# A decoder layer on eight cores: the order of the first two token tiles, their loads and the weight conversions

### Which function is being tuned?

```python
def token_mixer(x, ...):
    p = jnp.einsum("bsd,dc->bsc", x, w_in)
    b_a, c_a, v_a, val_b, gate_b, g_a, g_b = jnp.split(p, splits, axis=-1)
    y_a = b_a * causal_depthwise_conv(c_a * v_a, conv_a_w)            # 3 taps
    y_a = jnp.einsum("bsc,cd->bsd", y_a, w_out_a)
    u = val_b * jax.nn.sigmoid(gate_b)                                # the GLU
    u = causal_depthwise_conv(u, conv_b_w) + conv_b_bias              # 31 taps
    u = jax.nn.silu(layernorm(u, ln_b_gamma, ln_b_beta))
    y_b = jnp.einsum("bsc,cd->bsd", u, w_out_b)
    merged = jax.nn.sigmoid(g_a) * y_a + jax.nn.sigmoid(g_b) * y_b
    return jnp.einsum("bsd,de->bse", merged, w_o)

x = layernorm(alpha * x + token_mixer(x, ...), ...)
x = layernorm(alpha * x + jnp.square(relu(x @ w_up)) @ w_down, ...)
```

### What was edited?

The GLU runs in pairs (tile, weight block): tiles 0 and 1 of the order go through blocks 0 and 1 in turn, then tile 0 finishes blocks 2 and 3, then tile 1; tiles 2 to 7 go as before. The first tile and the first block are loaded in quarters, the second tile and the second block in halves, with the second tile ahead of the second block. The first conversion is issued behind the second tile, three at once there; the others follow two, two, two and one to a tile.

```diff
+GLU_PAIRS = [(0, 0), (1, 0), (0, 1), (1, 1), (0, 2), (0, 3), (1, 2), (1, 3)]
+GLU_PAIRS += [(k, m) for k in range(2, 8) for m in range(4)]
+GLU_AT = {(k, 2 * m + j): 2 * n + j for n, (k, m) in enumerate(GLU_PAIRS) for j in range(2)}
...
     do("prologue")
-    do("convert", A0)
-    for k in range(8):
-        if k == 0:
-            do("first_pair")
-        for j in range(2 if k == 0 else 0, 8):
-            do("glu", k, j)
+    for k, m in GLU_PAIRS:
+        do("glu_pair", k, m)
+        for j in (2 * m, 2 * m + 1):
...
+        if m < 3:
+            continue
         if k + 2 < 8:
             do("x_load_first", k + 2)
-            for blk in ((A0 + 1, A0 + 2), (A0 + 3, A0 + 4), (A0 + 5, S30), (S30 + 1,), (S30 + 2,), (S30 + 3,))[k]:
+        if k < 6:
+            for blk in ((), (A0, A0 + 1, A0 + 2), (A0 + 3, A0 + 4), (A0 + 5, S30), (S30 + 1, S30 + 2),
+                        (S30 + 3,))[k]:
                 do("convert", blk)
...
+            def glu_pair(k, m):
+                x = xbf[k % 2]
+                landed = [((xb_in[k % 2], 16 * (k // 2 + 1)), (glu_w_in[m], 16))]
+                if (k, m) == (0, 0):
+                    landed = [((first_in[q], 32),) for q in range(3)] + landed
+                elif (k, m) == (1, 0):
+                    landed = [((first_in[0], 48),)] + landed
+                elif (k, m) == (0, 1):
+                    landed = [((first_in[1], 48),)] + landed
+                n, step = GLU_AT[k, 2 * m], 8 // len(landed)
+                if len(landed) > 1:
+                    b = {(j, which): bank(("val", "gate")[which], n + j) for j in range(2) for which in range(2)}
+                    for p, waits in enumerate(landed):
+                        for sem_, value in waits:
+                            w.wait_ge(sem_, value)
+                        for j in range(2):
+                            for which, done in ((0, val_mm), (1, gate_mm)):
+                                mm = sums(b[j, which][:, :], [(wB(2 * m + j, kc, which), x[:, kc, :])
+                                                              for kc in range(p * step, p * step + step)],
+                                          start=p == 0, stop=p == len(landed) - 1)
...
             def prologue():
-                e.dma_start(out=xbf[0][:, 0:4, :], in_=xblk[2, :, 0:4, :]).then_inc(x0a_in, 16)
-                e.dma_start(out=hB[0][:, 0:2048], in_=wblk[0, :, 0:2048]).then_inc(w0a_in, 16)
-                e.dma_start(out=xbf[0][:, 4:8, :], in_=xblk[2, :, 4:8, :]).then_inc(xb_in[0], 16)
-                e.dma_start(out=hB[0][:, 2048:4096], in_=wblk[0, :, 2048:4096]).then_inc(glu_w_in[0], 16)
-                for m in range(1, 4):
+                for q in range(4):
+                    x_done, w_done = (first_in[q], first_in[q]) if q < 3 else (xb_in[0], glu_w_in[0])
+                    c, o = slice(2 * q, 2 * q + 2), slice(1024 * q, 1024 * q + 1024)
+                    e.dma_start(out=xbf[0][:, c, :], in_=xblk[FO[0], :, c, :]).then_inc(x_done, 16)
+                    e.dma_start(out=hB[0][:, o], in_=wblk[0, :, o]).then_inc(w_done, 16)
+                w.wait_ge(first_in[0], 32)
+                e.dma_start(out=xbf[1][:, 0:4, :], in_=xblk[FO[1], :, 0:4, :]).then_inc(first_in[0], 16)
+                e.dma_start(out=xbf[1][:, 4:8, :], in_=xblk[FO[1], :, 4:8, :]).then_inc(xb_in[1], 16)
+                w.wait_ge(first_in[1], 32)
+                e.dma_start(out=hB[1][:, 0:2048], in_=wblk[1, :, 0:2048]).then_inc(first_in[1], 16)
+                e.dma_start(out=hB[1][:, 2048:4096], in_=wblk[1, :, 2048:4096]).then_inc(glu_w_in[1], 16)
+                for m in range(2, 4):
                     e.dma_start(out=hB[m], in_=wblk[m]).then_inc(glu_w_in[m], 16)
-                e.dma_start(out=xbf[1][:], in_=xblk[3]).then_inc(xb_in[1], 16)
...
             def x_load_first(k):
-                w.wait_ge(gate_mm, 8 * (k - 1))
+                w.wait_ge(gate_mm, GLU_AT[k - 2, 7] + 1)
```

More of the change, by code:

```diff
@@ L359, in build_nc @@
         xh_in = sem("x_halo_in")
-        x0a_in, w0a_in = sem("x0_first_half_in"), sem("w0_first_half_in")
         glu_w_in = wct[0:4]
+        first_in = sems("first_quarters_in", 2) + [wct[4]]
         xf_in = sems("x_again_in", 8)
@@ L394, in build_nc @@
         uses = []
-        count_ld, count_ct, times = [0] * NS, [16 * (k < 4) for k in range(NS)], {}
+        count_ld, count_ct, times = [0] * NS, [16, 16, 16, 16, 32], {}
         for n, (blk, i, half) in enumerate(weight_uses()):
@@ L441, in stored_u0 @@
         def stored_u0(tile, j):
-            m = 8 * FO.index(tile) + j
+            m = GLU_AT[FO.index(tile), j]
             return u0_out[m % 24], 16 * (m // 24 + 1)
@@ L547, in use_weights @@
                 slot[0] = uses[n].slot
[L549 to L558, removed]
+            def glu_pair(k, m):
[18 more added lines that the diff above has]
+                                          start=p == 0, stop=p == len(landed) - 1)
+                                if p == len(landed) - 1:
+                                    mm.then_inc(done, 1)
+                    return
+                for sem_, value in landed[0]:
+                    w.wait_ge(sem_, value)
@@ L559, in first_pair @@
                 for j in range(2):
                     for which, done in ((0, val_mm), (1, gate_mm)):
[L561 to L571, removed]
+                        b = bank(("val", "gate")[which], n + j)
@@ L573, in glu_halo @@
+                        sums(b[:, :], [(wB(2 * m + j, kc, which), x[:, kc, :]) for kc in range(8)]).then_inc(done, 1)
             def glu_halo(j):
@@ L695, in down_half @@
                 sums(b[:, 0:H], pairs[20:], start=False).then_inc(half_mm, 1)
-            walk(dict(use_weights=use_weights, first_pair=first_pair, glu=glu, glu_halo=glu_halo, conv=conv,
+            walk(dict(use_weights=use_weights, glu_pair=glu_pair, glu_halo=glu_halo, conv=conv,
                       lnc_stats=lnc_stats, ln1_stats=ln1_stats, ln2_stats=ln2_stats, half_stats=half_stats,
@@ L724, in glu @@
             def glu(k, j):
-                m = 8 * k + j
+                m = GLU_AT[k, j]
                 w.wait_ge(gate_mm, m + 1)
@@ L729, in glu, with glu_pair @@
                              scale=0.5).then_inc(glu_tanh, 1)
-            def first_pair():
-                glu(0, 0)
-                glu(0, 1)
+            def glu_pair(k, m):
+                glu(k, 2 * m)
+                glu(k, 2 * m + 1)
             def glu_halo(j):
@@ L889, in end @@
                     w.wait_ge(y_out[e_], 16 * LAST + 32)
-            walk(dict(glu=glu, first_pair=first_pair, glu_halo=glu_halo, conv=conv, conv_sums=conv_sums,
+            walk(dict(glu_pair=glu_pair, glu_halo=glu_halo, conv=conv, conv_sums=conv_sums,
                       lnc_stats=lnc_stats, ln1_stats=ln1_stats, ln2_stats=ln2_stats, lnc_out=lnc_out,
@@ L1162, in half_scale @@
                                 op=ALU.mult).then_inc(half_tail, 1)
-            walk(dict(prologue=prologue, glu=glu, first_pair=first_pair, glu_halo=glu_halo, conv_sums=conv_sums,
+            walk(dict(prologue=prologue, glu_pair=glu_pair, glu_halo=glu_halo, conv_sums=conv_sums,
                       late_taps=late_taps, lnc_stats=lnc_stats, ln1_stats=ln1_stats, ln2_stats=ln2_stats, s1a=s1a,
@@ L1298, in glu, with glu_pair @@
             def glu(k, j):
-                m, i = 8 * k + j, FO[k]
+                m, i = GLU_AT[k, j], FO[k]
                 w.wait_ge(glu_mul, m + 1)
                 e.dma_start(out=u0d[j, :, HL + i * T:HL + (i + 1) * T], in_=ust[m % 24]).then_inc(u0_out[m % 24], 16)
-            def first_pair():
-                glu(0, 0)
-                glu(0, 1)
+            def glu_pair(k, m):
+                glu(k, 2 * m)
+                glu(k, 2 * m + 1)
             def glu_halo(j):
@@ L1360, in half_out @@
                 e.dma_start(out=yblk[LAST, :, e_, c], in_=u[:, e_, c]).then_inc(y_out[e_], 16)
-            walk(dict(prologue=prologue, glu=glu, first_pair=first_pair, glu_halo=glu_halo, spread=spread,
+            walk(dict(prologue=prologue, glu_pair=glu_pair, glu_halo=glu_halo, spread=spread,
                       late_taps_load=late_taps_load, weights_ahead=weights_ahead, use_weights=use_weights,
```

### What does the profiler show before the change?

How to read it: one execution, slowest core, us unless ns; L and a number is a source line. 1 busy time by engine, 2 the same in 40 slices (tenths; PEclk the granted TensorE clock), 3 DMA queues, 4 the chain that set the end, 5 groups by cost and what they waited for, 6 DMA issues and landing times.

```text
span 2197.5 us, 33837 instructions; the slowest of 8 cores (2182.9 to 2197.5 us)
## 1 busy us (share of the span) xinstructions
PE 2137.8 (97%) x11570; PEld 978.4 (45%) x11570; DVE 1068.7 (49%) x1453; ACT 908.1 (41%) x1442; POOL 645.8 (29%) x542
## 2 busy tenths in 40 slices
PE   6999999999999989999999999999999999999997
PEld 2444444434444434444444444444444444444456
DVE  2111363822356023733568547853686366753604
ACT  1111232454335614464335533563346334652473
POOL 1000040504424043504432234404450444130232
PEclk9999999999999999999999999999999999999999
DMA  9997759899767996667866556565657555545466
GB/s 151 140 148 141 195 148 215 215 202 177 219 216 164 214 224 207 200 188 166 252 214 191 174 193 214 179 186 181 202 172 214 184 178 185 177 149 180 148 217 204
DMA packets 114889, 413.40 MB, mean 188 GB/s; under 512 B 14624, under 2 KB 61984, under 8 KB 74784
## 3 DMA queue, kind: packets, MB, share of 16 engines
q1 hardware_dynamic: 90576, 310.49, 45.5%
q0 software_dynamic: 13776, 81.86, 22.4%
q10 hardware_dynamic: 10368, 18.88, 2.3%
HBM read 432.15 MB, written 58.79 MB: 223 GB/s over the span
## 4 chain that ended last, share of the span: by engine, by line
PE 78%; DMA 12%; DVE 4%; issue 2%; ACT 2%; POOL 1%; SPq 0%; ACTq 0%; DVEq 0%; POOLq 0%
PE ps L542 74%; DMA wbf<-wsl 6%; PE ps L590 4%; DMA wsl<-wblk 3%; DVE sgt L1025 1%; DMA h<-wblk 1%; ACT tA L849 1%; DMA u0d<-cvb 1%; DMA wsl<-wbf 1%; POOL u L1233 0%; POOL u L1230 0%; PE ps L600 0%; SPq L1323 0%; DVE cvb L1012 0%; DVE sgt L1021 0%
## 5 line engine op out<-in xcount | busy, mean ns | idle before, releaser
L542 PE MATMUL ps<-xbf,wsl 128*128 128x512 bf16 x2624 | 585.3, 380 | 5.4 <-DVE apre L1033 3.1
L542 PE MATMUL ps<-bx,wsl 128*128 128x512 bf16 x2560 | 572.5, 380 | 6.2 <-DMA wsl<-wblk 4.4
L542 PE MATMUL ps<-h,wsl 128*128 128x512 bf16 (+1 forms) x2752 | 550.3, 362 | 10.5 <-DMA wsl<-wblk 9.8
L542 PEld LDWEIGHTS ps<-h,wsl 128*128 128x128 bf16 x2752 | 270.5, 98 | 286.6 <-issue 21.0
L542 PEld LDWEIGHTS ps<-xbf,wsl 128*128 128x128 bf16 x2624 | 253.9, 98 | 316.7 <-issue 18.0
L542 PEld LDWEIGHTS ps<-bx,wsl 128*128 128x128 bf16 x2560 | 248.2, 98 | 316.9 <-issue 24.9
L542 PE MATMUL ps<-xbf,h 128*128 128x512 bf16 x1024 | 226.9, 383 | 18.5 <-DMA h<-wblk 18.5
L977 DVE SCALAR_TENSOR_TENSOR u<-un,cwn_s,u 128x512 f32<-128x512 bf16 x224 | 195.9, 874 | 40.3 <-ACT u L747 20.0
L1230 POOL TENSOR_TENSOR u<-u,mu 128x512 f32<-128x512 f32 x64 | 91.0, 1422 | 415.4 <-ACT mu L764 415.2
L849 ACT ACTIVATE tA<-ps 128x512 f32<-128x512 f32 x256 | 151.5, 592 | 119.8 <-PE ps L542 94.5
L1042 DVE TENSOR_TENSOR tA<-ps,tA 128x512 f32<-128x512 f32 x128 | 86.7, 688 | 211.9 <-PE ps L542 178.9
(11 more groups left out here) (101 smaller groups left out, 1661.5 us busy)
## 6 DMA issues: line engine op xcount, KB each, us to landing
wsl<-wbf SPq DMA_DIRECT2D x226, 1024.0 KB, 5.7
wsl<-wblk POOLq DMA_DIRECT2D x38, 1024.0 KB, 15.7
rep<-u0d SPq DMA_DIRECT2D x256, 135.0 KB, 4.0
wbf<-wsl SPq DMA_DIRECT2D x22, 1024.0 KB, 19.4
yblk<-res ACTq DMA_DIRECT2D x56, 256.0 KB, 5.5
xbf<-xblk POOLq DMA_DIRECT2D x13, 1024.0 KB, 12.9
wbf<-wblk POOLq DMA_DIRECT2D x10, 1024.0 KB, 25.0
xft<-xblk POOLq DMA_DIRECT2D x32, 256.0 KB, 7.1
```

The source lines that it names most:

```text
L542: m = e.matmul(out, lhsT=l, rhs=r, start=start and k == 0, stop=stop and k == len(pairs) - 1)
```

### What were the times without the change?

| | before |
|---|---|
| median of 3 runs | 2196.04 us (2195.95 to 2196.9) |
| the profiled execution: its time, its span | 2199.04 us, 2197.5 us |
| cores of the profiled execution | 2182.9 to 2197.5 us |
| TensorE busy | 2137.8 us (97%) |
| granted TensorE clock, mean | 0.990 to 0.995 of full speed |
| chain of waits: PE, DMA | 78%, 12% of the span |
| PE idle on `h<-wblk`, 0 to 420 us | 18.5 us in 3 waits |
| PE idle on `rep<-u0d`, 0 to 420 us | 3.9 us in 1 wait |
| first conversion issued | 6.58 us |
| last conversion issued | 189.41 us |

### What happened to the run time?

The kernel now needs 0.67% more time.

Slower. The changed kernel took 2209.36 and 2210.76 us, against 2192.49 to 2196.9 us before: 1.0067 times the time before (95% interval 1.0046 to 1.0089). Executions in which one die ran longer at a lower granted clock are left out, here two (2352 and 2366 us, at 0.91 to 0.93) and in the experiments likewise.

The account below looks back on a forecast made before the run. At the start TensorE was taken as bound first by arriving data, then by its matmuls. Pairing saves 3.0 us, late conversions cost about 1 us, net 2 us: 2194.0 us, between 2190.0 and 2199.0 us.

Parts of the forecast that it names:

- no measurable change: Whole kernel: time within 0.2% of before, chance 0.65; faster by over 0.2% had 0.2, slower 0.15.
- the start: GLU projections, first 190 us: pairing tiles ends three block products at about 38.6 instead of 41.6 us, 3.0 us saved.
- the old pace of loading: First weight and tile loads: 7.37 us per 1 MB block, so transfers complete at 20.40, 27.77 and 35.14 us.
- the size of the backlog: At the halo store: conversions displaced from about 7 to 73 us delay its landing, costing TensorE about 1 us.
- the slack that it named: DMA engines, full until 150 us before, had slack only near 180 us, at a share of 0.44.
- The forecast's way to slower: At the halo store: displaced conversions still in line, landing slips by 10 us, time 2203 us; slower had chance 0.15.
- the 3.0 us are off the path: GLU start: the 3.0 us gain shortens the path, as blocks 2 and 3 arrive (42.5, 49.9) before wanted (45.5, 52.4).

### Why was the prediction wrong?

The forecast was 2194 us, between 2190 and 2199, with no measurable change as the likeliest; the change cost 0.67% (2209.4 and 2210.8 us).

**The main cause** is the late start of the conversions. The kernel before with nothing but that took 2218 and 2226 us, against 2200 to 2210 us on its chip; the changed kernel with the conversions put back took 1.0006 times the time before (0.9989 to 1.0022). In the changed kernel all ten conversions are squeezed between 75 and 212 us (the last is issued at 185.71 us and lands 26.2 us later). From 90 to 195 us the software DMA queue never runs dry (236 packets against 237 of the stores from 180 to 195 us, still one for one), the stores of the GLU products get 0.44 MB out from 150 to 180 us where it was 2.11 before, and SyncE reaches the store of the halo (the 32 columns of GLU products ahead of the core's first token) at 215.64 instead of 193.87 us. TensorE then waits 17.4 us instead of 3.9 for the spread that reads it. Holding back two conversions until after the spread took that wait to at most 2.7 us and the time to 1.0004 of before (0.9992 to 1.0017).

**Right: the start.** The forecast took 3.0 us off it, by tiles in pairs at the old pace of loading, with the second block in at 35.14 us and three block products done at 38.6. The second block landed at about 35.2 us, and three products were done at about 38.6: of their 96 matmuls 72 were left at 22.84 us, at 0.219 us each. Only the first tile and block came later than it had them, at 22.70 instead of 20.40 us. TensorE's waits for weights fell by 3.0 us on the slowest core (18.5 to 15.5), and the last load of `x` of the GLU phase was issued 2.4 us sooner in the median core (185.1 against 187.5). No run took the pairs and the finer loads apart; the first wait, which the loads in quarters shorten, fell by 1.26 us.

**Wrong: the size of the backlog.** The forecast saw the DMA engines idle for some 14 us, the work done later, and the halo's landing as the place where a backlog is paid in full, and put it at "about 1 us"; it measured 13.5. The 1 us does not come out of the forecast's own figures: 14 us of work against the slack that it named, 180 to 190 us at a share of 0.44 and so 5.6 us, leaves some 8 us. The idle time was 16 us from 50 to 75 us alone. And the slack did more than hold spare engine time: whenever the software queue ran dry, the piled-up stores left, 2.11 MB from 150 to 180 us before against 0.44 MB after. Taking it away delays the whole line of stores ahead of the halo's, not just the bytes displaced; that this is what lifts 8 us to 13.5 is argued, not measured. The forecast's way to slower, at a chance of 0.15 (the halo landing 10 us late, 2203 us), is the nearest to what came, but it came larger and by another path: the halo's store was not long in landing (4.52 instead of 15.23 us) but 21.8 us late in being issued. The spread went out some 11 us later (220.24 against 209.17 us), while TensorE was ready for it 3.7 us sooner (207.7 against 211.4 us).

**Wrong in part: that the 3.0 us are off the path.** In the changed kernel they end where TensorE meets the halo. With the conversions early, the first spread goes out at 203.7 to 209.7 us with the pairs and at 203.7 to 209.2 without; TensorE gets there sooner and waits longer. With the last two conversions held as well, no core waits for the spread. The slowest core's time, the metric here, is still 0.9996 of before with the pairs and 0.9998 without, and a longer wait for reloaded weights near 420 us stands in place of the spread's (median 7.3 and 10.2 us, against 2.3). But the mean span of the eight cores, over ten and eight executions, is 2191.6 us with the pairs and 2193.6 without (2.0 us less, 95% interval 1.0 to 2.9), as in the kernel before (2193.6). So some 2 of the 3 us do come through once the halo is out of the way. Where the third goes was not tried.

### What carries over to other kernels?

Where two DMA queues share the engines, look at what each gets in the stretch before a deadline, not at the engines' share alone: here a queue of big packets that never ran dry starved one of small packets, and everything in line there was late, while the share was 1.01 in both kernels from 100 to 150 us. Filling an idle stretch of the DMA engines with work is worth as much as the slack that it leaves later, so background copies belong at the start, or behind the transfer that TensorE will wait for. A gain at the start only reaches the end if the next thing waited for is set by TensorE and not by a DMA queue.

### What did the runs show of the hardware?

With both queues backed up, the DMA engines of the changed kernel sent packets one for one: 463 to 464 from 90 to 120 us, 501 to 502 from 120 to 150, 481 to 479 from 150 to 180 us (software first). In the kernel before it was 158 to 159 from 170 to 180 us, but 148 to 65 from 120 to 130 us, also with stores under way; why so few there stays open. By share of time it was 95.3 to 97.0% against 5.1 to 5.6%, so a software packet took about 1 us of an engine (97.0% of 30 us x 16 / 481) and a hardware one 0.05 (5.3% / 479). And a queue that is backed up holds its issuer: SyncE, which issued a store in 0.32 us at 193.46 us of the kernel before, stood up to 23.12 us in one in the changed kernel and up to 22.49 us in the kernel before.
